# First Gram product made in the front, 48 merge-gate products made in the delta rule's last scan, and one low part made earlier

### What does this kernel compute?

```python
def _gated_delta_chunked(q, k, v, g, beta):        # one direction; CHUNK = 64
    kk = jnp.einsum("nbhid,nbhjd->nbhij", kc, kc)  # Gram product of a chunk's keys
    lower = jnp.where(strict, bc[..., :, None] * kk * decay, 0.0)
    sol = lax.linalg.triangular_solve(lower + I, rhs, ...)
    u, w = sol[..., :DV], sol[..., DV:]
    ...
    _, o = lax.scan(step, S0, (qc, kc, u, w, qk, gc))    # chunk after chunk

def _mixer(h, ...):
    proj = h @ w_in                                # holds q, k, v, z and gate_a, gate_b
    o_a = _deltanet_branch(...)                    # both directions of the rule above
    o_b = _neighbourhood_attention(q_b, k_b, v_b, rpb)
    merged = sigmoid(gate_a) * (o_a @ w_oa) + sigmoid(gate_b) * (o_b @ w_ob)
    return merged @ w_out
...
# then 16 experts: (silu(xe @ wg) * (xe @ wu)) @ wd, and the final norm
```

### What was edited?

1. The Gram product of the keys of the first unit, the two masked products made from it on VectorE (`inv` and `xT`) and the subtraction on GpSimd move from the start of the delta rule's stage to the end of the front's. The buffers are laid out ahead of both stages for that.
2. The weights of the first two gate tiles are loaded and split in the delta rule's stage, tile 1 into a buffer of its own. The 48 products of gate tile 0 are issued by TensorE in the last two turns of the delta rule's loop, in groups of 3, 6, 4, 4 and 16. In the attention stage everything on the gates stands one tile further on, and its last set has none.
3. In the merge stage the low part `low(KD)` is made behind the second last job instead of the last.

```diff
 phase_front, TensorE, VectorE, GpSimd, each at its end:
+                pe.wait_ge(first["part_in"][1][0], 16)
+                for t in range(TPG):
+                    for c in range(2):
+                        own = slice(t * P + c * CHUNK, t * P + (c + 1) * CHUNK)
+                        k0 = first["cqkv"][:, 0, 1, own]
+                        mm = pe.matmul(ps[c * CHUNK:(c + 1) * CHUNK, 5, t * CHUNK:(t + 1) * CHUNK], k0, k0, start=True, stop=True)
+                mm.then_inc(gram_first, 1)
...
+                own = bcast(ps[:, 5, 0:TPG * CHUNK], 1, 2)
+                dve.wait_ge(gram_first, 1)
+                dve.wait_ge(first["dd_in"], 16)
+                for dst, q, done in ((first["delta"]["inv"][0], 0, near_first), (first["delta"]["xT"][0], 1, xT_first)):
+                    dve.tensor_tensor(dst[:, :, :, :].rearrange("p d t c -> p d (t c)"), own,
+                                      first["dd"][:, q, :, :, :].rearrange("p d t c -> p d (t c)"), ALU.mult).then_inc(done, 1)
+                dve.wait_ge(xT_first, 1)
...
+                pool.wait_ge(near_first, 1)
+                x = first["delta"]["inv"][0][:, :, :, :].rearrange("p d t c -> p (d t) c")
+                pool.tensor_tensor(x, bcast(first["identc"][:, :], 1, 2 * TPG), x, ALU.subtract).then_inc(inv_first, 1)
+                pool.wait_ge(inv_first, 1)

 phase_deltanet, SyncE:
                 load_gate(sp, a, first, 0)
+                sp.wait_ge(w_ps, NU)
+                load_gate(sp, a, first, 1)
                 sp.wait_ge(tokv_ps, NU)
 GpSimd, VectorE, TensorE, at their starts:
-                make_inv0(0)
+                pool.sem_inc(inv0_done, 1)
...
-                near_part(0)
-                make_xT(0)
+                dve.sem_inc(near_done, 1)
+                dve.sem_inc(xT_done, 1)
...
-                gram_k(0)
+                pe.sem_inc(gramk_ps, 1)
                 inv_turn(0, 0)
 TensorE:
+                TERMS = 3 * KD
+                products = iter(range(2 * TERMS))
+                def gates(count):
+                    for _ in range(count):
+                        u, r = divmod(next(products), TERMS)
+                        k, term = divmod(r, 3)
+                        if u == 0 and r == 0:
+                            pe.wait_ge(first["glo_done"], 1)
+                        w = (ghi, ghi, glo)[term][0][:, k, :]
+                        x = (m["hh"], m["hl"], m["hh"])[term][:, k, u * SEQ:(u + 1) * SEQ]
+                        mm = pe.matmul(ps[:, u, :], w, x, start=(r == 0), stop=(r == TERMS - 1))
+                        if r == TERMS - 1:
+                            mm.then_inc(first["gate_ps"], 1)
...
                         scan_kv(n - 2, 6)
+                    if n == NU + 1:
+                        gates(4)
...
                         scan_ws(n - 2, 7)
+                    if n == NU + 1:
+                        gates(4)
...
                         out_chunks(n - 2, (0, 3), True).then_inc(o_ps, 1)
+                    if n == NU + 1:
+                        gates(16)
...
                             scan_ws(n - 1, lv + 1)
+                            if n == NU and lv >= 2:
+                                gates(3)
...
                             scan_kv(n - 1, lv + 1)
+                            if n == NU and lv >= 2:
+                                gates(3)
...
                                 scan_ws(n - 1, 6)
+                                if n == NU:
+                                    gates(6)
 ScalarE, behind squares(n - 2):
+                    if n == NU:
+                        act.wait_ge(qk_done, NU)
+                        act.wait_ge(inv_done, step(NU - 1, LV - 1))
+                        act.wait_ge(w_ps, NU)
+                        for tile in range(2):
+                            act.wait_ge(first["wg_in"][tile], 16)
+                            act.activation(ghi[tile][:, :, :], gate_raw(first, tile), ACT.Copy).then_inc(first["ghi_done"], 1)
 VectorE:
+                def split_gate(tile):
+                    dve.wait_ge(first["ghi_done"], tile + 1)
+                    dve.wait_ge(u_ps[1], NU)
+                    dve.tensor_tensor(glo[tile][:, :, :], gate_raw(first, tile), ghi[tile][:, :, :].bitcast(F32),
+                                      ALU.subtract).then_inc(first["glo_done"], 1)
...
                             near_part(n + 1)
+                        if n == NU and lv in (1, 4):
+                            split_gate(lv // 4)

 phase_attention:
-                load_gate(sp, a, first, 1)
...
-                products = iter(range(GUNITS * TERMS))
+                products = iter(range(2 * TERMS, GUNITS * TERMS))
...
-                    if s < NSET:
+                    if s < NSET - 1:
                         gates(2 * TERMS)
 ScalarE (and split(s + 2) in the same way on VectorE):
-                split(0)
                 for s in range(NSET + 1):
-                    if s >= 1:
-                        keep_gate(2 * s - 2)
-                        keep_gate(2 * s - 1)
+                    if s < NSET:
+                        keep_gate(2 * s)
+                        keep_gate(2 * s + 1)
...
-                        if s + 1 < GTILES:
-                            split(s + 1)
+                        if s + 2 < GTILES:
+                            split(s + 2)

 phase_out, VectorE:
                     if g == 1 and j + 2 < KD:
                         low(j + 2)
-                low(KD)
+                    if r == JOBS - 2:
+                        low(KD)
                 low(KD + 1)
```

More of the change, by code:

```diff
@@ L175, in first_buffers @@
     first["dd_in"] = sem("dd_in")
+    for name in ("ghi_done", "glo_done", "gate_ps"):
+        first[name] = sem(name)
     first["ec_in"] = sem("ec_in")
@@ L364, in phase_front @@
         mats_out = [sem(f"mats_out{i}") for i in range(2)]
+        gram_first = sem("gram_first")
+        near_first = sem("near_first")
+        inv_first = sem("inv_first")
+        xT_first = sem("xT_first")
         def convolved(tile):
@@ L1075, in load_v, with gate_raw, delta_buffers, sb @@
     eng.dma_start(first["vT"][:, :, P:], src[:, :, CHUNK:SEQ - CHUNK]).then_inc(first["v_in"], 16)
+def gate_raw(first, tile):
+    return first["wg_second"] if tile == 1 else first["wg"][tile % 2]
 def load_gate(eng, a, first, tile):
     w = a["w_in"].rearrange("a (k p) n -> p (a k) n", p=P)
-    eng.dma_start(first["wg"][tile % 2], w[:, :, OFF_GA + tile * P:OFF_GA + (tile + 1) * P]).then_inc(first["wg_in"][tile % 2], 16)
+    eng.dma_start(gate_raw(first, tile), w[:, :, OFF_GA + tile * P:OFF_GA + (tile + 1) * P]).then_inc(first["wg_in"][tile % 2], 16)
+def delta_buffers(nc, ctx, prefix):
+    def sb(name, shape):
+        return ctx.enter_context(nc.sbuf_tensor(prefix + name, shape, F32))
+    return {"vnew": [[sb(f"vnew{i}{d}", [P, TPG, P]) for d in range(2)] for i in range(2)],
+            "wT": sb("wT", [P, 2, TPG, 2, CHUNK]), "kt": sb("kt", [P, TPG, P]),
+            "vb": [sb(f"vb{d}", [P, TPG, P]) for d in range(2)], "kd": [sb(f"kd{d}", [P, TPG, P]) for d in range(2)],
+            "qeT": [[sb(f"qeT{i}{d}", [P, TPG, P]) for d in range(2)] for i in range(2)],
+            "late_decay": sb("late_decay", [P, 2, TPG, CHUNK]), "xb": sb("xb", [P, 2, TPG, CHUNK]),
+            "xT": [sb(f"xTd{i}", [P, 2, TPG, CHUNK]) for i in range(2)],
+            "inv": [sb(f"inv{i}", [P, 2, TPG, CHUNK]) for i in range(2)],
+            "invT": [sb(f"invT{i}", [P, 2, TPG, CHUNK]) for i in range(2)],
+            "qkT": [sb(f"qkT{i}", [P, 2, TPG, CHUNK]) for i in range(2)]}
 def phase_deltanet(nc, a, m, ps, conv_dram, early_dram, rows_dram, mats_dram, first):
@@ L1104, in sem @@
             return sems[-1]
[L1106 to L1109, removed]
+        delta_buffers(nc, ctx, "kept_")
+        d_b = first["delta"]
+        vnew, wT, kt, vb, qeT, late_decay, xb, xT, qkT, inv, invT = (d_b[x] for x in
+            ("vnew", "wT", "kt", "vb", "qeT", "late_decay", "xb", "xT", "qkT", "inv", "invT"))
         spare = m["obT"][:, :, :].rearrange("p h t -> p (h t)")
@@ L1112, in phase_deltanet @@
         kd = [[spare[:, (2 + d) * SEQ:(3 + d) * SEQ].rearrange("p (t c) -> p t c", t=TPG) for d in range(2)],
[L1113 to L1120, removed]
+              [d_b["kd"][d][:, :, :] for d in range(2)]]
         state = [spare[:, 4 * SEQ + d * TOK:4 * SEQ + (d + 1) * TOK].rearrange("p (i c) -> p i c", i=NCHUNK) for d in range(2)]
@@ L1126, in phase_deltanet @@
         on = first["on"]
+        ghi, glo = first["attention"]["ghi"], first["attention"]["glo"]
         late_in = sem("late_in")
@@ L1557, in _ @@
                                 scan_ws(n - 1, 6)
+                                if n == NU:
+                                    gates(6)
+                assert not list(products)
             @block.scalar
@@ L1774, in phase_deltanet, with attention_buffers, sb @@
         nc.all_engine_barrier()
+ATT_SET = 4
+def attention_buffers(nc, ctx, prefix):
```

(29 more changed lines are left out.)

### What does the profiler show before the change?

One profiled execution on the slowest core, in us unless ns is written; L12 is line 12 of the kernel. 1 busy time (PEld: TensorE's weight loads), 2 busy tenths in 40 slices (PEclk: granted clock), 3 DMA queues, 4 the chain that ended last, 5 costly groups with the idle time before them and its releaser, 6 DMA issues.

```text
span 2228.8 us, 39360 instructions
## 1 busy us (share of the span) xinstructions
PE 2113.1 (95%) x15200; PEld 1722.2 (77%) x15200; DVE 1556.9 (70%) x1760; ACT 1165.2 (52%) x1331; POOL 405.1 (18%) x341
## 2 busy tenths in 40 slices
PE   4999999789989999999699999999999999999997
PEld 2777788677768887878578888888888888888885
DVE  5655425467744444634588888898888988888997
ACT  5233233223323444412367777777677767776775
POOL 5100033332310000003301011111011220111101
PEclk9999999899989999999799999999999999999998
DMA  8445458322232332653499999999999999999996
GB/s 314 156 164 162 136 140 265 116 69 82 72 110 86 105 100 95 215 186 115 172 372 365 383 392 384 384 378 383 389 391 380 384 380 380 393 379 385 385 384 276
DMA packets 278003, 579.78 MB, mean 260 GB/s; under 512 B 17176, under 2 KB 71773, under 8 KB 274813
## 3 DMA queue, kind: packets, MB, share of 16 engines
q1 hardware_dynamic: 268525, 552.41, 69.1%
q0 software_dynamic: 4752, 17.30, 2.9%
q10 hardware_dynamic: 4608, 8.39, 1.0%
HBM read 527.46 MB, written 50.59 MB: 259 GB/s over the span
## 4 chain that ended last, share of the span: by engine, by line
PE 48%; DVE 1%; ACT 1%; issue 0%; POOL 0%; ACTq 0%; DVEq 0%; POOLq 0%
PE ps L2919 46%; PE ps L2950 1%; PE ps L2913 1%; DVE wlow L3097 1%; ACT whigh L3023 0%; ACT hT L3012 0%; DVE oaT L3084 0%; DVE obT L3084 0%; DVE ye L3084 0%; DVE xe L3144 0%; DVE ye L3138 0%; POOL out_y L2889 0%; DVE ms_f L3079 0%; DVE xeT L3089 0%; DVE hidT L3124 0%
## 5 line engine op out<-in xcount | busy, mean ns | idle before, releaser
L2919 PE MATMUL ps<-whigh,xeT 128*128 128x512 f32 x2048 | 655.8, 394 | 1.5 <-DVE xeT L3089 1.5
L3097 DVE TENSOR_TENSOR wlow<-hT,whigh 128x2048 fp32r<-128x2048 f32 x192 | 432.0, 2284 | 63.0 <-ACT whigh L3023 63.0
L2919 PEld LDWEIGHTS ps<-whigh,xeT 128*128 128x128 f32 x2048 | 385.4, 188 | 80.6 <-issue 1.9
L2919 PE MATMUL ps<-wlow,xeT 128*128 128x512 f32 x1024 | 399.4, 390 | 0.0
L3023 ACT ACTIVATE whigh<-hT 128x2048 fp32r<-128x2048 f32 x192 | 358.6, 1911 | 10.4 <-PE ps L2919 10.4
L2919 PE MATMUL ps<-whigh,hidT 128*128 128x512 f32 x1024 | 328.0, 391 | 0.0
L3097 DVE TENSOR_TENSOR wlow<-oaT,whigh 128x2048 fp32r<-128x2048 f32 x94 | 212.3, 2286 | 38.8 <-ACT whigh L3023 38.8
L3097 DVE TENSOR_TENSOR wlow<-obT,whigh 128x2048 fp32r<-128x2048 f32 x96 | 217.9, 2284 | 21.1 <-ACT whigh L3023 21.1
L2919 PEld LDWEIGHTS ps<-whigh,hidT 128*128 128x128 f32 x1024 | 192.2, 188 | 40.5
L2919 PEld LDWEIGHTS ps<-wlow,xeT 128*128 128x128 f32 x1024 | 193.0, 188 | 38.0
L2919 PE MATMUL ps<-wlow,hidT 128*128 128x512 f32 x512 | 199.4, 389 | 0.0
(11 more groups left out here) (350 smaller groups left out, 3243.5 us busy)
## 6 DMA issues: line engine op xcount, KB each, us to landing
hT<-in_w_down SPq DMA_DIRECT2D x66, 1024.0 KB, 9.9
obT<-in_w_up SPq DMA_DIRECT2D x64, 1024.0 KB, 10.1
hT<-in_w_up SPq DMA_DIRECT2D x64, 1024.0 KB, 7.8
hT<-in_w_gate SPq DMA_DIRECT2D x62, 1024.0 KB, 10.6
oaT<-in_w_down SPq DMA_DIRECT2D x62, 1024.0 KB, 8.2
oaT<-in_w_gate SPq DMA_DIRECT2D x34, 1024.0 KB, 10.1
obT<-in_w_gate SPq DMA_DIRECT2D x32, 1024.0 KB, 8.0
oaT<-in_w_ada SPq DMA_DIRECT2D x20, 1024.0 KB, 8.1
```

Source lines behind the costliest of these rows:

```text
L2919: mm = pe.matmul(out, lhs[x], rhs[y], start=start and i == 0, stop=stop and i == 2)
L3097: dve.tensor_tensor(wlow[slot][:, :], raw[(FIRST + x) % RAW_SLOTS], whigh[slot][:, :].bitcast(F32), ALU.subtract).then_inc(low_done, 1)
```

### How fast was the old version?

| what | value |
|---|---|
| time, median of 3 runs (lowest, highest) | 2231.48 us (2229.75, 2232.86) |
| the profiled execution's own time, and its span | 2230.5 us, 2228.8 us |
| TensorE busy | 2113.1 us, 95% of the span |
| VectorE busy | 1556.9 us, 70% |
| ScalarE busy | 1165.2 us, 52% |
| GpSimd busy | 405.1 us, 18% |
| delta rule stage (its first and last instruction) | 401.7 to 649.3 us |
| attention stage | 650.5 to 881.3 us |
| first low part of a gate tile, VectorE, 128x1024 | 1.30 us |

### What was predicted before the run?

The span was taken as one chain of stages with barriers, TensorE-bound in the expert stage. Terms 8.1 + 1.3 + 1.5 + 1 - 4 = 7.9 us saved gave 2223.5 us, range 2218.5 to 2228.

### Faster or slower?

The kernel needs nearly the same time, 0.5% more.

| | kernel before | kernel after |
|---|---|---|
| median (lowest, highest) | 2231.96 us (2229.75, 2234.6), 5 runs | 2245.75 us (2240.36, 2247.16), 5 runs |
| ratio, 95% interval | | 1.005 (1.0037 to 1.0063) |
| profiled execution: its time, its span | 2230.5 us, 2228.8 us | 2240.36 us, 2238.7 us |

The change makes the kernel slower by 0.5 to 0.6 per cent. The profiled execution of after is the fastest of its five. In the two traces the time goes as follows; a row runs from one landmark to the next (the first turn of the delta rule on TensorE, ScalarE's copy of `wT` for the last unit, the first instruction of attention, the first `wj_hi` of the merge, the first long run of the expert stage, the end).

The account below looks back on a forecast made before the run.

Parts of the forecast that it names:

- The end of attention: Attention's last set: without its 48 gate products the last turn of probabilities follows VectorE at once, 8.1 us saved.
- The start of attention: Attention's first 6.5 us: a busier TensorE in the scan may keep the granted clock up, counted as 1.5 us saved.
- The last scan: Delta rule's end: 48 products go into TensorE's waits; groups of four and six and two VectorE splits lose 4 us.
- The rival account: Last scan: clock stays low, gates take 22 us against 10.7 idle, scan grows 13 us; 2234.5 us, no separate chance given.
- The start of the delta rule: First turn comes 2.9 us sooner, but the front's end barrier some 1.5 us later: net 1.3 us saved.
- The merge: Merge stage: making the low part earlier saves 1 us.
- The expert stage: Behind the earlier stages, its waits are TensorE's throughout, so their gains or losses should arrive at the end.

### Why was the prediction wrong?

**The main cause.** The forecast was 2223.5 us; the kernel took 2245.75, against 2231.96 before. The step that failed is a term put at nothing without a reason: the forecast priced attention's first 6.5 us and its last set, and took for granted that the sets between them, with their gates one tile further on, would run as before. They did not. SyncE issues the transfers of attention in a fixed order. The loads of gate tiles 7 and 11 stand behind the load of attention's next values (v), and that load waits until TensorE has turned (transposed) the values before it, in sets 6 and 10. Before, gate tiles 7 and 11 were used a set later; after the change they are used in the very set in which the wait ends. TensorE stood still twice, 8.1 and 8.3 us, and ran behind each at a granted clock of 0.69 and 0.64 for eight microseconds, another 5.4 us. With only the v loads queued one gate tile later the changed kernel took 2219.27 us, ratio 0.9943 to before (0.9924 to 0.9962), 26.5 us below the changed kernel. With only such a wait put into the kernel before, it took 2253.85 us, ratio 1.0095 (1.0078 to 1.0112), 22 us above it.

The clock behind the waits is the lower of TensorE's two levels for part of the time: products of 512 columns stand 0.43 us apart right behind a wait (748.04, 748.47) and 0.227 us at the full clock. The Trainium skill, page "TensorE: Matmul & The Clock Gate", section "What's actually happening", says that TensorE's clock passes a gate that is set by how busy the engine has lately been, with 1.2 GHz for an idle one. By that rule each long wait is followed by a slow stretch, and the traces here agree: 0.69 and 0.64 in the changed kernel, 0.68 and 0.62 in the kernel before with the wait added.

With the v loads put right, that is queued one gate tile later, the saving was 2231.89 - 2219.27 = 12.6 us, where the forecast added up to 7.9. So the other terms were off as well, some too high and some too low, as follows.

**The end of attention was right, and a little small.** Said: 8.1 us, since the last turn of probabilities would follow VectorE at once instead of standing behind 48 products. From the last set's score products to the merge it was 881.60 - 862.48 = 19.1 us before, and with the v load put right 875.97 - 865.68 = 10.3 us: 8.8 us.

**The start of attention.** Said: the busier scan may keep the clock up, counted as 1.5 us. In attention's first 6.5 us the granted clock was 0.56 before, 0.74 after the change, and 1.00 with the v load put right: 0.18 x 6.5 = 1.2 us in the changed kernel and 0.44 x 6.5 = 2.9 us in that last case, from the clock alone, since TensorE is busy for all of it in each. With the 8.8 us it makes up the 11.5 us by which attention is shorter there than before (219.62 against 231.10).

**The last scan cost more than said.** Said: 4 us lost, 2 of them for the groups of four and six products and 2 for VectorE's two splits, while the groups of three fit the waits almost wholly, since TensorE was idle for 10.7 us against 10.9 needed. The last scan grew from 26.32 to 33.13 us, and to 32.38 with the v load put right. In two other traces without products in it (the kernel before with the wait added, and the changed kernel with its gate products put back) it took 27.75 us, so the growth is 4.6 to 6.8 us. Two things were mis-sized.

The room was smaller. Of the 10.7 idle us, 2.3 lie ahead of 631.0 us, about where the first group comes, and 2.0 at the barrier behind the last output turn. From 631.0 to that turn at 647.88 TensorE was busy 10.49 of 16.88 us in the kernel before, which leaves 6.4. An estimate from these numbers is that 10.9 - 6.4 = 4.5 us had to stand out even at the full clock.

The first groups of three were dearer. With the v load put right, the scan's steps on TensorE came 1.8 us later than before behind the first split and the first group, and 3.1 us later behind the second. These two groups ran at the lower clock, with products 0.43 us apart. The four groups of three behind them, at the full clock, added 0.4 us together; the six and the two fours added 2.4 us, near the 2 forecast, and the sixteen nothing. In the changed kernel itself the first three groups ran at the lower clock (631.05 to 632.63 for the third), and the steps behind them came 3.8 us later.

The rival account, that the clock stays at its lower level for all the 48 products and the scan grows by 13 us, does not hold: the granted clock of the stretch was 0.89 to 0.90, and the growth was about half of that or less.

**The start of the delta rule.** Said: 1.3 us net. The chain from ScalarE's last eviction of the front to the delta rule's first turn on TensorE took 6.2 us before and 4.3 to 4.4 us in the four traces with the part moved, 1.9 us less.

**The merge was undersized.** Said: 1 us. The moved low part took away a wait of 3.24 us, and the stretch from the merge's start to the experts' first long run is 3.7 to 5.4 us shorter in the four traces that have it (299.61, 299.27, 298.44 and 297.91 us against 303.29; with only the wait added to the kernel before it was 304.21). With the gate products put back and only the two small parts left (the first Gram product in the front, the low part earlier), the kernel took 2224.23 us, ratio 0.9962 (0.995 to 0.9975). So the move of the products itself is worth 2224.23 - 2219.27 = 5.0 us, once the loads keep pace. Between the traces of these two kernels 11.5 us are gained in attention and 4.6 lost in the scan; the remainder is within what the delta rule's unchanged units vary by (215.91 to 219.64 us).

**The expert stage.** Said: it passes on what the earlier stages give or lose. It took 1043.9 us before and 1043.8 after.

### What carries over to other kernels?

When a stage's work is moved one step ahead, every producer of it must move too: list, for each step, when its load can be issued, and look above all at waits for something else that stand ahead of it in the same queue's program. A load whose lead will shrink from one set to none leaves no mark in any average of the profile before, so it is found by reading the queue's order and the timeline of its issues, not the busy shares. Price a new wait of TensorE with the slow stretch behind it: with such waits put into the kernel before, 16.1 us of waits cost 22 us. And count idle time only where the moved work can stand: of the 10.7 idle us counted for the last scan 6.4 were between the first place for a product and the last.

### What did the runs show of the hardware?

- A wait of TensorE of 8.1 to 8.3 us was followed, all four times in two kernels, by a stretch of eight microseconds at a mean granted clock of 0.62 to 0.69, at about a third of the wait's own price on top (2.5 to 3.1 us).
- Large products of TensorE near the end of a stage went with a higher clock behind the barrier: in attention's first 6.5 us the granted clock was 0.55 to 0.56 in the three kernels without products late in the scan, and 1.00 in both with them and the v load put right. In the changed kernel itself it was 0.74, so the full clock is not a fixed result of the products, and what makes the difference is not shown.
- The same program of the delta rule's units took 215.91 to 219.64 us in six profiled executions, at a granted clock of 0.96 in the slowest and 0.98 in the fastest. A single trace does not show gains of 2 us there.
